# Down projection of twelve of sixteen token tiles by seven block products in place of eight

## Chip, cores and metric

One Trainium2 chip (trn2), all 8 cores. Every core runs the same program on its own 8,192 tokens and no core talks to another. The time is the device time of the slowest core in microseconds (us), the median of the runs.

## The reference

A decoder layer with two mixers side by side, and a gated feed-forward network behind it:

```python
proj = jnp.einsum('bsd,dc->bsc', x, w_in[l])
...
h = layer_norm(alpha * x + mix, ln1_g[l], ln1_b[l])
x = layer_norm(alpha * h + swiglu_ffn(h, w_gate_up[l], w_down[l]), ln2_g[l], ln2_b[l])

def swiglu_ffn(h, w_gate_up, w_down):
    gu = jnp.einsum('bsd,df->bsf', h, w_gate_up)
    gate, up = gu[..., :D_FF], gu[..., D_FF:]
    return jnp.einsum('bsf,fd->bsd', jax.nn.silu(gate) * up, w_down)
```

The model width is 1,024, the inner width D_FF is 2,816. What matters here is the last product, the down projection: the gated activations `a` (tokens x 2,816) times `w_down` (2,816 x 1,024).

## The kernel before, in words

A core's 8,192 tokens are 16 tiles (`mt` 0 to 15) of 512 tokens. The function `ffn` runs a tile in 34 slots. The first 22 (NJ) are gate and up: slot `j` makes 16 matmuls (lines L696 and L699), ScalarE takes the tanh of the gate (L708), and VectorE makes two passes (L710, L713), of which the second writes row block `j` of `a`, in bf16, to the tile `aT`. The other 12 slots are the down projection (L808): two halves of 512 output columns, each in chunks of four row blocks of `a` (`DN_GROUPS`, the last one of two). For each row block and each of four blocks of 128 tokens there is one matmul of 128x128 by 512 columns, accumulated in one PSUM bank per block of tokens: 22 x 4 x 2 = 176 matmuls a tile. At the end of a half VectorE adds the four banks to the residual `hr` (L821) and takes statistics for the layer norm (L231).

The work of the next tile's front part is laid into the slots by the table that `plan` makes: the projections v, p, s and u of the next tile in slots 0 to 11 (lines L472, L516, L570, L595), the output projection (L629) in slots 13, 15, 17 and 19, its layer norm (L246, L249, then the copy L652 by ScalarE) one slot behind each, and in the down slots 1, 2, 3 and 8 the transposes of the next tile's normalised `h` into `hT`. From tile 2 on these are DMA transposes issued by ScalarE; `hT` is what the gate and up matmuls read, so they start once the last of these is over. `run_slot` writes a slot's matmuls first and the work behind them after, so the table sets each engine's order. Every engine runs its own list in order and waits on semaphores.

Weights come through a ring of 7 buffers of 512 KB (`ring`), loaded by SyncE (SP). `issue_to` keeps the loads some six slots ahead: the load for a slot waits until TensorE is done with the slot seven before it. SP's list is in order too: what waits in it holds back all loads behind it. From the third tile on the weights are read as bf16 copies that the kernel has put into DRAM (`scr_gu`, `scr_dn`).

Two small float buffers matter as well: `gvr` takes the v projection (ScalarE's gelu L480, in slots 0 to 3), `t1r` the spatial gate's product. The reciprocal root of every layer norm is a one-column operation on GpSimd (POOL, L241), which VectorE's second pass (L249) waits for.

## Time and profile before

| | |
|---|---|
| time, median of 3 runs | 2447.12 us (2446.36, 2447.12, 2452.76) |
| profiled execution, span of the slowest core | 2443.1 us (the other cores from 2438.9) |
| what lies around the span | 4.0 us, if that execution took the median |
| TensorE (PE) busy | 2394.3 us, 98% |
| VectorE (DVE) busy | 1493.1 us, 61% |
| ScalarE (ACT) busy | 413.8 us, 17% |
| GpSimd (POOL) busy | 180.7 us, 7% |
| granted TensorE clock, mean of each core | 0.996 to 0.997 |

The profile is of one execution. A busy share is a mean over stages with different limits, so what a change in one stage is worth is read from that stage. A row such as `L808 PE MATMUL ps<-sb_ring,sb_aT 128*128 128x512 bf16` names the line of the kernel, the engine, the operation, the tile written and those read, the sizes and types. A bracket at the end of a row of the timeline tells how long the engine was idle before it and what it waited for. The profile has no row for the profiled execution's own device time, so its span is set beside the median of the runs.

### The profile page before, as it was taken

To read this page: it belongs to the slowest core of one execution; us is meant where nothing else is said; L and a number is where in the kernel's file an instruction comes from. 1 tells how busy PE (TensorE), PEld (TensorE's weight loads), DVE (VectorE), ACT (ScalarE), POOL (GpSimd) and SP (SyncE) were. 2 spreads that over 40 slices of the span, in tenths; PEclk is the share of its full clock that TensorE was granted. 3 is DMA by queue.
4 is the path that set the end of the run, shared out by engine and by line. 5 is a ranking of instruction groups with operands and counts; after the bars stand their busy time and mean duration, and the time that the engine had idled before them with its cause. 6 is when DMAs were issued, how large, how long until landed. Compare 5 with 4: busy or idle time off the path is not lost.

```text
span 2443.1 us, 33626 instructions; the slowest of 8 cores (2438.9 to 2443.1 us)
## 1 busy us (share of the span) xinstructions
PE 2394.3 (98%) x11221; PEld 1103.4 (45%) x11447; DVE 1493.1 (61%) x2360; ACT 413.8 (17%) x678; POOL 180.7 (7%) x333
## 2 busy tenths in 40 slices
...
GB/s 185 147 162 221 226 230 187 143 176 169 150 157 155 155 173 155 155 144 170 163 154 173 154 147 157 166 181 141 159 143 172 169 149 162 153 158 155 155 187 107
DMA packets 161529, 400.94 MB, mean 164 GB/s; under 512 B 66992, under 2 KB 67120, under 8 KB 159184
## 3 DMA queue, kind: packets, MB, share of 16 engines
...
q14 instruction: 74, 0.61, 0.1%
...
## 4 chain that ended last, share of the span: by engine, by line
PE 94%; DMA 3%; DVE 1%; issue 1%; POOL 0%; DVEq 0%; POOLq 0%; ACT 0%; SPq 0%; ACTq 0%
PE ps L696 24%; PE ps L699 24%; PE ps L808 22%; PE ps L629 8%; PE ps L516 4%; PE ps L595 4%; PE ps L472 4%; DMA sb_ring<-w_down 2%; DMA sb_ring<-wpT 1%; PE ps L570 1%; PE ps L441 0%; DMA scr_dn<-sb_ring 0%; PE ps L855 0%; DVE sb_lnst L231 0%; PE ps L889 0%
## 5 line engine op out<-in xcount | busy, mean ns | idle before, releaser
L696 PE MATMUL ps<-sb_hT,sb_ring 128*128 128x512 bf16 x2796 | 662.8, 380 | 2.3 <-ACT sb_hT L673 1.3
L699 PE MATMUL ps<-sb_hT,sb_ring 128*128 128x512 bf16 x2700 | 656.3, 379 | 6.0
L808 PE MATMUL ps<-sb_ring,sb_aT 128*128 128x512 bf16 x2643 | 584.6, 379 | 6.0 <-DMA sb_ring<-w_down 2.6
L696 PEld LDWEIGHTS ps<-sb_hT,sb_ring 128*128 128x128 bf16 x2816 | 275.5, 98 | 333.9 <-issue 3.7
L699 PEld LDWEIGHTS ps<-sb_hT,sb_ring 128*128 128x128 bf16 x2816 | 275.5, 98 | 332.3
L710 DVE SCALAR_TENSOR_TENSOR sb_silr<-sb_silr,ps 128x512 f32<-128x512 f32 x352 | 241.5, 686 | 274.1 <-ACT sb_silr L708 273.2
L808 PEld LDWEIGHTS ps<-sb_ring,sb_aT 128*128 128x128 bf16 x2704 | 263.9, 98 | 321.0 <-issue 5.1
L708 ACT ACTIVATE sb_silr<-ps 128x512 f32<-128x512 f32 x352 | 207.5, 594 | 867.3 <-PE ps L699 670.9
L821 DVE SCALAR_TENSOR_TENSOR sb_hr<-sb_hr,ps 128x512 f32<-128x512 f32 x120 | 74.4, 683 | 437.9 <-PE ps L808 437.9
L713 DVE SCALAR_TENSOR_TENSOR sb_aT<-sb_silr,ps 128x512 bf16<-128x512 f32 x352 | 242.0, 688 | 63.1 <-DVE sb_silr L710 61.5
L241 POOL TENSOR_TENSOR sb_lnst<-sb_lnst,sb_mhalf 128x1 f32<-128x1 f32 x191 | 111.7, 585 | 1697.9 <-DVE sb_lnst L238 1697.9
L629 PE MATMUL ps<-sb_wout,sb_mixT 128*128 128x512 bf16 x954 | 216.7, 379 | 0.4
L231 DVE BATCH_NORM_STATS2 sb_lnst<-sb_hr 128x6 f32<-128x512 f32 x254 | 171.1, 689 | 14.5 <-DVE sb_hr L638 0.9
L629 PEld LDWEIGHTS ps<-sb_wout,sb_mixT 128*128 128x128 bf16 x960 | 93.9, 98 | 113.3
L480 ACT ACTIVATE sb_gvr<-ps 128x512 f32<-128x512 f32 x60 | 35.8, 597 | 539.0 <-PE ps L472 516.2
L652 ACT ACTIVATE sb_hbr<-sb_hr 128x1024 bf16<-128x1024 f32 x64 | 67.7, 1057 | 321.8 <-DVE sb_hr L249 321.8
L516 PE MATMUL ps<-sb_xT,sb_wp 128*128 128x512 bf16 x478 | 112.6, 379 | 0.8 <-DVE sb_bias L411 0.6
L595 PE MATMUL ps<-sb_xT,sb_wu 128*128 128x512 bf16 x466 | 110.0, 379 | 0.7
L472 PE MATMUL ps<-sb_wv,sb_xT 128*128 128x512 bf16 x463 | 109.4, 379 | 0.1
L638 DVE SCALAR_TENSOR_TENSOR sb_hr<-sb_hr,ps 128x512 f32<-128x512 f32 x128 | 86.6, 677 | 20.7 <-PE ps L629 17.0
L249 DVE SCALAR_TENSOR_TENSOR sb_hr<-sb_hr,sb_lnst,sb_b1B 128x1024 f32<-128x1024 f32 x64 | 82.2, 1284 | 12.5 <-DVE sb_hr L246 12.5
L246 DVE SCALAR_TENSOR_TENSOR sb_hr<-sb_hr,sb_lnst,sb_g1B 128x1024 f32<-128x1024 f32 x64 | 81.8, 1279 | 0.0
...
## 6 DMA issues: line engine op xcount, KB each, us to landing
sb_ring<-scr_gu SPq DMA_DIRECT2D x315, 512.0 KB, 3.5
sb_ring<-scr_dn SPq DMA_DIRECT2D x144, 512.0 KB, 3.6
out<-sb_hr SPq DMA_DIRECT2D x62, 512.0 KB, 3.2
sb_hr<-x SPq DMA_DIRECT2D x61, 512.0 KB, 4.7
sb_ring<-w_gate_up POOLq DMA_DIRECT2D x37, 512.0 KB, 13.5
...
scr_gu<-sb_ring SPq DMA_DIRECT2D x22, 512.0 KB, 10.6
sb_ring<-w_down POOLq DMA_DIRECT2D x16, 512.0 KB, 16.5
```

Of the source, the lines that this page charges most:

```text
L231: S.task("dve", lambda v: v.bn_stats(out=lnst[:, r, 6 * c:6 * c + 6], in_=src), reads=[name], writes=[f"lnst{r}_{c}"])
L241: S.task("pool", lambda g: g.tensor_tensor(out=lnst[:, r, 15:16], in0=lnst[:, r, 14:15], in1=mhalf[:], op=ALU.pow), reads=[f"lnve{r}", "mh ...
L472: ins = t.matmul(ps[:, bk, :], lhsT=src[:, k, b * 128:(b + 1) * 128], rhs=wv[:, k, :], start=(k == 0), stop=(k == 7))
L516: ins = t.matmul(ps[:, bk, :], lhsT=wp[:, k, g * 128:(g + 1) * 128], rhs=src[:, k, :], start=(k == 0), stop=(k == 7))
L595: ins = t.matmul(ps[:, bk, :], lhsT=wu[:, k, h * 128:(h + 1) * 128], rhs=src[:, k, :], start=(k == 0), stop=(k == 7))
L629: ins = t.matmul(ps[:, b_, :], lhsT=mixT[:, k, b * 128:(b + 1) * 128], rhs=wout[:, k, n_ * 512:(n_ + 1) * 512], start=(k == 0), stop=(k == 7))
L696: ins = t.matmul(ps[:, bg, :], lhsT=ring[:, s, 256 * k:256 * k + 128], rhs=hT[:, k, :], start=(k == 0), stop=(k == 7))
L699: ins = t.matmul(ps[:, bu, :], lhsT=ring[:, s, 256 * k + 128:256 * k + 256], rhs=hT[:, k, :], start=(k == 0), stop=(k == 7))
L708: S.task("act", lambda a: a.activation(out=silr[:, q, :], in_=ps[:, bg, :], func=AF.Tanh, scale=0.5), excl=[bn(bg)], writes=[f"sil{q}"])
L710: S.task("dve", lambda v: v.scalar_tensor_tensor(out=silr[:, q, :], in0=silr[:, q, :], scalar=1.0, in1=ps[:, bg, :], op0=ALU.add, op1=ALU. ...
L713: S.task("dve", lambda v: v.scalar_tensor_tensor(out=aT[:, j, :], in0=silr[:, q, :], scalar=0.5, in1=ps[:, bu, :], op0=ALU.mult, op1=ALU.m ...
L808: ins = t.matmul(ps[:, bd[b], :], lhsT=aT[:, k, b * 128:(b + 1) * 128], rhs=ring[:, s, 512 * kk:512 * kk + 512], start=(k == 0), stop=(k = ...
```

## The change

For tiles 3 to 14 (`W_TILES`) the down projection is done as a product of 2x2 blocks with seven products (Strassen's scheme in Winograd's form). The activations are cut by tokens (the two blocks of 128 in each pair) and by row blocks (0 to 10, 11 to 21); the weights by row blocks and by output halves. Four sums of activation blocks (S1 to S4, `s1_make` to `s4_make`) are made by VectorE in every such tile, S1 in three pieces in slots 15, 19 and 22. S1, and S2 after it, stand in the memory of `gvr` and of half of `t1r` (now one tile `gt`), S3 and S4 in `aT` itself. Four sums of weight blocks (T1 to T4) are made once, in tile 2, in eleven steps: `t_load` reads one row block of all four weight blocks into half of `gt`, `t_make` makes four subtractions on GpSimd and stores the result to a new DRAM buffer `scr_t`. Each product has three slots of 4, 4 and 3 row blocks, and each row block two matmuls (one per pair of token blocks): 7 x 11 x 2 = 154 matmuls a tile in 21 slots, with 21 loads in place of 12. Sums that two results share are carried on by copying a PSUM bank into another one on ScalarE (`fork`), and the matmuls then go on accumulating there. P5 goes into two results, so it is added to `hr` twice: 12 additions a tile in place of 8. The chunks of the other four tiles are 4, 4, 3, 4, 4, 3 row blocks.

```diff
-DN_GROUPS = (4, 4, 4, 4, 4, 2)
+DN_GROUPS = (4, 4, 3, 4, 4, 3)
+DN_K0 = (0, 4, 8, 11, 15, 19)
+KH = NJ // 2
+W_TILES = range(3, NMT - 1)
+W_ORDER = ([(1, g) for g in range(3)] + [(5, g) for g in range(3)] + [(2, 0), (2, 1)] + [(6, g) for g in range(3)] +
+           [(2, 2)] + [(7, g) for g in range(3)] + [(3, g) for g in range(3)] + [(4, g) for g in range(3)])
...
         xT = sb("xT", [128, 8, 512], BF16)
-        gvr = sb("gvr", [128, 2, 512], F32)
+        gt = sb("gt", [128, 4, 512], F32)
...
+            if kind == "w" and a > 3:
+                nk, t = DN_GROUPS[g], T_PLACE[a]
+                return (ring[:, s, 0:512 * nk], None, scr_t[t, g, :, 0:nk, :].rearrange("p k c -> p (k c)"),
+                        [f"scrt{k}" for k in range(DN_K0[g], DN_K0[g] + nk)])
...
+        def t_load(k):
+            g, kk = place(k)
+            for h in range(2):
+                S.dma("sp", tg_v[:, k % 2, 2 * h:2 * h + 2, :], scr_dn[h, g::3, :, kk, :].rearrange("q p c -> p q c"),
+                      reads=[f"scrd{h}{g}", f"scrd{h}{g + 3}"], writes=[TG_N[k % 2][h]])
+
+        def t_make(k):
+            t = [tg_v[:, k % 2, f, :] for f in range(4)]
+            n0, n1 = TG_N[k % 2]
+            for o, x, y, rd, wr in ((0, 2, 0, n1, n0), (2, 3, 2, n1, n1), (3, 3, 0, n0, n1), (1, 1, 3, n1, n0)):
+                S.task("pool", lambda e, o=o, x=x, y=y: e.tensor_tensor(out=t[o], in0=t[x], in1=t[y], op=ALU.subtract),
+                       reads=[n0, n1], writes=[wr])
+            g, kk = place(k)
+            S.dma("sp", scr_t[:, g, :, kk, :].rearrange("f p c -> p f c"), tg_v[:, k % 2, :, :],
+                  reads=[n0, n1], writes=[f"scrt{k}"])
...
-                for b, s in enumerate((1, 2, 3, 8)):
+                for b, s in enumerate((2, 4, 5, 14) if mt in W_TILES else (1, 2, 3, 8)):
                     fill[NJ + s].append(it_t(m, b))
+            if mt in W_TILES:
+                for s, k0, k1 in ((15, 0, 4), (19, 4, 8), (NJ, 8, KH)):
+                    fill[s].insert(0, (None, lambda k0=k0, k1=k1: s1_make(k0, k1), 0))
+                fill[NJ].insert(1, (None, s3_make, 0))
+            if mt == W_TILES[0] - 1:
+                for k in range(KH):
+                    fill[11 + 2 * k].append((None, lambda k=k: t_load(k), 0))
+                    fill[13 + 2 * k].append((None, lambda k=k: t_make(k), 0))
             return fill
...
+        def s1_make(k0, k1):
+            S.task("dve", lambda v: v.tensor_tensor(out=s1_v[:, k0:k1], in0=a_part(7, k0, k1), in1=a_part(4, k0, k1),
+                                                    op=ALU.add),
+                   reads=a_names(7, k0, k1) + a_names(4, k0, k1), writes=S1_N)
+
+        def s3_make():
+            S.task("dve", lambda v: v.tensor_tensor(out=a_part(7, 0, KH), in0=a_part(1, 0, KH), in1=a_part(7, 0, KH),
+                                                    op=ALU.subtract),
+                   reads=a_names(1, 0, KH) + S1_N, writes=a_names(7, 0, KH))
+
+        def s2_make(q):
+            S.task("dve", lambda v: v.tensor_tensor(out=s1_v[:, :, q], in0=s1_v[:, :, q], in1=a_part(1, 0, KH)[:, :, q],
+                                                    op=ALU.subtract),
+                   reads=a_names(1, 0, KH) + S1_N, writes=S1_N)
+
+        def s4_make(q):
+            S.task("dve", lambda v: v.tensor_tensor(out=a_part(2, 0, KH)[:, :, q], in0=a_part(2, 0, KH)[:, :, q],
+                                                    in1=s1_v[:, :, q], op=ALU.subtract),
+                   reads=S1_N, writes=a_names(2, 0, KH))
+
...
+        def ffn_w(mt, fill, rs):
...
+            def fork(src, dst):
+                for q in range(2):
+                    S.task("act", lambda a, x=bk[src, q], y=bk[dst, q]: a.activation(
+                        out=ps[:, y, :], in_=ps[:, x, :], func=AF.Copy), excl=[bn(bk[src, q]), bn(bk[dst, q])])
...
+            REGION = {1: "x", 2: "x", 5: "e", 6: "y", 3: "y", 7: "z", 4: "w"}
+            SEEDS = {1: "y", 6: "z", 7: "w"}
+
+            def done(i):
+                if i in SEEDS:
+                    fork(REGION[i], SEEDS[i])
+                if i == 5:
+                    for q in range(2):
+                        s2_make(q)
+                    for q in range(2):
+                        evict(q, 0, 1, bk["e", q], ALPHA, False)
+                        evict(q, 1, 1, bk["e", q], ALPHA, False)
+                    free("e")
+                if i == 2:
+                    for q in range(2):
+                        s4_make(q)
+                    for q in range(2):
+                        evict(q, 0, 0, bk["x", q], ALPHA, False)
+                    free("x")
+                    for q in range(2):
...
+            for c, (i, g) in enumerate(W_ORDER):
...
+                    for q in range(2):
+                        first = i in (1, 5) and g == 0
+
+                        def f(t, q=q):
+                            for kk in range(DN_GROUPS[g]):
+                                k = DN_K0[g] + kk
+                                lhs = s1_v[:, k, q, :] if i in (5, 6) else a_part(i, k, k + 1)[:, 0, q, :]
+                                ins = t.matmul(ps[:, bk[r, q], :], lhsT=lhs, rhs=ring[:, s, 512 * kk:512 * kk + 512],
+                                               start=(first and kk == 0), stop=(last and kk == DN_GROUPS[g] - 1),
+                                               skip_group_check=True)
+                            return ins
+                        k0 = DN_K0[g]
+                        rd = S1_N if i in (5, 6) else a_names(i, k0, k0 + DN_GROUPS[g])
+                        S.task("pe", f, reads=[f"ring{s}"] + rd, writes=() if first else [bn(bk[r, q])],
+                               excl=[bn(bk[r, q])] if first else ())
+                    if last and i in SEEDS:
+                        for q in range(2):
+                            bk[SEEDS[i], q] = bank_seed()
+
+                run_slot(fill[NJ + c] + [(pe, (lambda i=i: done(i)) if last else None, 99)])
```

The name P1 to P7 stands for the products in `W_ORDER`, which is also their order: P1, P5, two slots of P2, P6, the last slot of P2, P7, P3, P4. The other pieces of the diff give every half of a row block of `aT` a name of its own for the waits, and mark PSUM banks that may be copied into.

How the change moves instructions is shown at three places. In the rows `x3` means three in a row, and a bracket names the semaphores that are waited for: `sem_` and an engine, or `dsem_` and a DMA queue.

First, VectorE at the end of the gate and up slots of tile 3. Before, from the layer norm in slot 20 to the additions of the first half (L246 and L249 are the norm's passes, L710 and L713 the passes of slots 20 and 21):

```order
L246 SCALAR_TENSOR_TENSOR sb_hr<-sb_hr,sb_lnst,sb_g1B 128x1024
L249 SCALAR_TENSOR_TENSOR sb_hr<-sb_hr,sb_lnst,sb_b1B 128x1024 [waits sem_dve,sem_pool]
L710 SCALAR_TENSOR_TENSOR sb_silr<-sb_silr,ps 128x512 [waits sem_act]
L713 SCALAR_TENSOR_TENSOR sb_aT<-sb_silr,ps 128x512 [waits sem_dve,sem_pe]
L710 SCALAR_TENSOR_TENSOR sb_silr<-sb_silr,ps 128x512 [waits sem_act]
L713 SCALAR_TENSOR_TENSOR sb_aT<-sb_silr,ps 128x512 [waits sem_dve,sem_pe]
L821 SCALAR_TENSOR_TENSOR sb_hr<-sb_hr,ps 128x512 [waits sem_pe]
```

Now, from slot 18's second pass over the output projection's first row, then from slot 21's passes on (L771 and L774 are L710 and L713, L698 is L638, L864 is S1, L869 S3, L874 S2, L893 an addition):

```order
L774 SCALAR_TENSOR_TENSOR sb_aT<-sb_silr,ps 128x512 [waits sem_dve,sem_pe]
L864 TENSOR_TENSOR sb_gt<-sb_aT 128x1024 [waits sem_dve]
L698 SCALAR_TENSOR_TENSOR sb_hr<-sb_hr,ps 128x512 [waits dsem_sp3,sem_pe]
...
L771 SCALAR_TENSOR_TENSOR sb_silr<-sb_silr,ps 128x512 [waits sem_act]
L774 SCALAR_TENSOR_TENSOR sb_aT<-sb_silr,ps 128x512 [waits sem_dve,sem_pe]
L864 TENSOR_TENSOR sb_gt<-sb_aT 128x768 [waits sem_dve]
L869 TENSOR_TENSOR sb_aT<-sb_aT 128x22x128 [waits sem_dve]
L874 TENSOR_TENSOR sb_gt<-sb_gt,sb_aT 128x11x128 [waits sem_pe]
L893 SCALAR_TENSOR_TENSOR sb_hr<-sb_hr,ps 128x512
```

A piece of S1 now stands ahead of the output projection's additions in slot 19 (and another one in slot 15), and the last piece behind slot 21's second pass.

Second, TensorE at the same place. Before, the first two chunks of the down projection:

```order
L808 MATMUL ps<-sb_ring,sb_aT 128x512 [waits dsem_sp2,sem_dve]
L808 MATMUL ps<-sb_ring,sb_aT 128x512 x15
L808 MATMUL ps<-sb_ring,sb_aT 128x512 [waits dsem_sp3]
L808 MATMUL ps<-sb_ring,sb_aT 128x512 x15
```

Now, the last slots of P1 (on `aT`) and the first of P5 (on `gt`, where S1 stands):

```order
L971 MATMUL ps<-sb_ring,sb_aT 128x512 [waits dsem_sp6]
L971 MATMUL ps<-sb_ring,sb_aT 128x512 x7
L971 MATMUL ps<-sb_ring,sb_aT 128x512 [waits dsem_sp7]
L971 MATMUL ps<-sb_ring,sb_aT 128x512 x5
L971 MATMUL ps<-sb_ring,sb_gt 128x512 [waits dsem_sp0,sem_dve]
```

Before, no matmul after the first waited for VectorE in the first chunks; now the 23rd of the stage does, for the last piece of S1.

Third, SP in tile 2 and ScalarE at the start of tile 3. Before, SP's list at the start of tile 2's down loads:

```order
L104 DMA sb_ring<-scr_gu 128x2048 [waits sem_pe,dsem_sp1]
L104 DMA sb_ring<-scr_dn 128x2048 [waits sem_pe,dsem_sp2]
L104 DMA sb_ring<-scr_dn 128x2048 [waits sem_pe,dsem_sp3]
```

Now (rows that write `scr_t` are the stores of `t_make`, rows that write `sb_gt` the loads of `t_load`), and below it ScalarE's list from the transposes of tile 2 into tile 3 (L540 is the gelu L480):

```order
L110 DMA sb_ring<-scr_gu 128x2048 [waits sem_pe,dsem_sp1]
L110 DMA sb_ring<-scr_dn 128x2048 [waits sem_pe,dsem_sp2]
L110 DMA scr_t<-sb_gt 128x4x512 [waits sem_pool,dsem_sp3]
L110 DMA sb_gt<-scr_dn 128x2x512 [waits dsem_sp6,dsem_sp4]
L110 DMA sb_gt<-scr_dn 128x2x512 [waits dsem_sp5]
L110 DMA sb_ring<-scr_dn 128x2048 [waits sem_pe]
...
L110 DMA_TRANSPOSE sb_hT<-sb_hbr 128x8x128 [waits sem_act] x4
L540 ACTIVATE sb_gt<-ps 128x512 [waits sem_pe,sem_pool,dsem_sp3]
L769 ACTIVATE sb_silr<-ps 128x512 [waits sem_pe,sem_dve]
```

Between the ring's loads SP now has a store that waits for GpSimd, and behind it the loads of the next step; and the first gelu of tile 3 waits for GpSimd and for a DMA of SP's queue.

## Rows read from the trace of the kernel before

**Rows 1.** The page, busy time of each engine and its share of the span

```profile
PE 2394.3 (98%) x11221; PEld 1103.4 (45%) x11447; DVE 1493.1 (61%) x2360; ACT 413.8 (17%) x678; POOL 180.7 (7%) x333
```

**Rows 2.** The page, the chain of waits that ended last, by engine

```profile
PE 94%; DMA 3%; DVE 1%; issue 1%; POOL 0%; DVEq 0%; POOLq 0%; ACT 0%; SPq 0%; ACTq 0%
```

**Rows 3.** Timeline of TensorE, one down stage and what follows (start, duration, engine, instruction)

```profile
1084.25 38.15 PE L808 MATMUL ps<-sb_ring,sb_aT 128*128 128x512 bf16 x172
1122.24 1.89 PE L472 MATMUL ps<-sb_wv,sb_xT 128*128 128x512 bf16 x8
```

**Rows 4.** Timeline of all engines, slots 17 to 21 of the same tile

```profile
1064.17 0.69 DVE L710 SCALAR_TENSOR_TENSOR sb_silr<-sb_silr,ps 128x512 f32<-128x512 f32 x1 [1.80 <-ACT sb_silr L708]
...
1075.04 0.69 DVE L710 SCALAR_TENSOR_TENSOR sb_silr<-sb_silr,ps 128x512 f32<-128x512 f32 x1 [1.80 <-ACT sb_silr L708]
...
1084.61 1.06 ACT L652 ACTIVATE sb_hbr<-sb_hr 128x1024 bf16<-128x1024 f32 x1 [6.40 <-DVE sb_hr L249]
```

**Rows 5.** Timeline at the start of the down stage, first and last of twelve tiles

```profile
636.09 5.13 PE L808 MATMUL ps<-sb_ring,sb_aT 128*128 128x512 bf16 x22
640.07 0.69 DVE L713 SCALAR_TENSOR_TENSOR sb_aT<-sb_silr,ps 128x512 bf16<-128x512 f32 x1 [0.17 <-DVE sb_silr L710]
...
2279.34 10.96 PE L808 MATMUL ps<-sb_ring,sb_aT 128*128 128x512 bf16 x49
2283.96 0.69 DVE L713 SCALAR_TENSOR_TENSOR sb_aT<-sb_silr,ps 128x512 bf16<-128x512 f32 x1 [0.17 <-DVE sb_silr L710]
```

**Rows 6.** Groups by line and shape, VectorE (count, busy us, mean ns, idle before)

```profile
L246 DVE SCALAR_TENSOR_TENSOR sb_hr<-sb_hr,sb_lnst,sb_g1B 128x1024 f32<-128x1024 f32 x64 | 81.8, 1279 | 0.0
L238 DVE TENSOR_SCALAR sb_lnst<-sb_lnst 128x1 f32<-128x1 f32 x191 | 29.4, 154 | 21.2 <-DVE sb_lnst L235 1.2
L545 DVE TENSOR_TENSOR sb_pB<-sb_pA 128x512 f32<-128x512 f32 x16 | 11.1, 692 | 1.7
L380 DVE COPY sb_xT<-ps 128x1024 bf16<-128x1024 bf16 x4 | 2.8, 692 | 9.9 <-PE ps L377 9.8
```

**Rows 7.** Groups by line and shape, ScalarE

```profile
L708 ACT ACTIVATE sb_silr<-ps 128x512 f32<-128x512 f32 x352 | 207.5, 594 | 867.3 <-PE ps L699 670.9 <-DVE sb_lnst L238 84.9 <-DVE sb_lnst L235 41.9
```

**Rows 8.** Groups by line and shape, GpSimd

```profile
L553 POOL TENSOR_TENSOR sb_pC<-sb_pA,sb_icf 128x16 f32<-128x16 f32 x8 | 5.9, 735 | 28.2 <-DVE sb_pA L545 28.2
L556 POOL TENSOR_TENSOR sb_mixT<-sb_pC,sb_xp 128x16 bf16<-128x16 f32 x16 | 4.1, 256 | 4.2 <-POOL sb_pC L553 4.0 <-ACT sb_gur L603 0.3
```

**Rows 9.** Timeline, tile 2 from slot 19 to the start of tile 3

```profile
482.73 0.55 POOL L241 TENSOR_TENSOR sb_lnst<-sb_lnst,sb_mhalf 128x1 f32<-128x1 f32 x1 [10.27 <-DVE sb_lnst L238]
486.71 38.15 PE L808 MATMUL ps<-sb_ring,sb_aT 128*128 128x512 bf16 x172
526.68 0.60 ACT L480 ACTIVATE sb_gvr<-ps 128x512 f32<-128x512 f32 x1 [37.81 <-PE ps L472]
```

**Rows 10.** DMA issues, 487 to 502 us (count, KB each, median us to landing)

```profile
sb_ring<-scr_dn SPq DMA_DIRECT2D x5, 512.0 KB, 4.3
```

**Rows 11.** Timeline of TensorE, gaps in the first 90 us (in brackets)

```profile
34.52 1.95 PE L423 MATMUL ps<-sb_aT,sb_ring 128*128 128x128 bf16 x32 [1.91 <-DMA sb_ring<-wpT]
...
82.33 0.61 PE L667 MATMUL ps<-sb_ident,sb_hbr 128*128 128x128 bf16 x8 [1.61 <-DVE sb_hr L246]
85.33 1.01 PE L667 MATMUL ps<-sb_ident,sb_hbr 128*128 128x128 bf16 x8 [2.40 <-DVE sb_lnst L238]
```

**Rows 12.** Windows (length, busy PE, PEld, DVE, ACT, POOL; clock, DMA share, GB/s)

```profile
83.40:90.30 6.90, 3.70 (x15) 1.82 (x16) 5.85 (x12) 2.71 (x3) 1.47 (x2) 0.51 0.66 161
```

**Rows 13.** Windows, a down stage of tile 1 and one with DMA transposes

```profile
363.00:374.00 11.00, 10.95 (x56) 5.10 (x55) 0.00 (x0) 1.02 (x1) 0.00 (x0) 1.00 1.00 353
1084.00:1104.00 20.00, 19.89 (x92) 9.11 (x93) 3.60 (x6) 2.03 (x3) 0.00 (x0) 1.00 0.98 177
```

**Rows 14.** DMA issues, 1091 to 1092 us

```profile
sb_ring<-scr_dn SPq DMA_DIRECT2D x1, 512.0 KB, 12.3
sb_hT<-sb_hbr ACTq DMA_TRANSPOSE x1, 14.2
```

More of the change, by code:

```diff
@@ L153, in build_nc @@
     scr_dn = nc.dram_tensor("scr_dn", [2, 6, 128, 4, 512], BF16, kind="Internal").ap()
+    scr_t = nc.dram_tensor("scr_t", [4, 3, 128, 4, 512], BF16, kind="Internal").ap()
     with ExitStack() as es:
@@ L210, in bank, with bank_seed @@
             free_banks.append(b)
+            whole[b] = True
             return b
         def bank_hold():
-            return free_banks.popleft()
+            b = free_banks.popleft()
+            whole[b] = True
+            return b
+        def bank_seed():
+            b = next(b for b in free_banks if whole[b])
+            free_banks.remove(b)
+            return b
         def bank_release(b):
@@ L293, in issue_to @@
                 else:
[L294 removed]
+                    S.dma("sp", dst, kept, reads=names, writes=[f"ring{s}"])
                 issued[0] += 1
@@ L453, in xs @@
             if mt == 1:
-                return aT[:, 0:8, :], [f"aT{i}" for i in range(8)]
+                return aT[:, 0:8, :], AT(*range(8))
             return xT[:], XT
@@ L749, in plan @@
         def plan(mt, ln2):
-            fill = [[] for _ in range(NS)]
+            fill = [[] for _ in range(len(slots[mt]))]
             for b, it in enumerate(ln2):
@@ new lines, in plan, with a_part, a_names @@
+            if mt == W_TILES[0] - 1:
+                for k in range(KH):
+                    fill[11 + 2 * k].append((None, lambda k=k: t_load(k), 0))
+                    fill[13 + 2 * k].append((None, lambda k=k: t_make(k), 0))
+            return fill
+        def a_part(i, k0, k1):
+            lo = 0 if i in (1, 7) else KH
+            return a_v[:, lo + k0:lo + k1, :, 1 if i in (4, 7) else 0, :]
+        def a_names(i, k0, k1):
+            lo = 0 if i in (1, 7) else KH
+            return [f"a{'B' if i in (4, 7) else 'A'}{lo + k}" for k in range(k0, k1)]
@@ L795, in ffn @@
             last = mt == NMT - 1
+            if mt in W_TILES:
+                ffn_w(mt, fill, rs)
+                return [it_ln2(mt, b, rs[b]) for b in range(4)]
             for c, (half, kg) in enumerate(chunks[:NG] if last else chunks):
-                issue_to(mt * NS + NJ + c + RING - 1, casts=False)
+                issue_to(START[mt] + NJ + c + RING - 1, casts=False)
                 if kg == 0:
```

152 lines of the change are left out of this document (112 added, 40 removed).

## The prediction

> **What bounds the kernel now.** I read the busy times first: TensorE is busy 98% of the span and no other engine over 61% [rows 1]. The chain of waits agrees: 94% of it is TensorE, 3% DMA [rows 2]. Then one down stage in TensorE's timeline: its first matmul starts at 1084.25, the next tile's first matmul at 1122.24 [rows 3]. That is 37.99 us for 176 matmuls, 0.2159 us each, with no room between. So a matmul taken away is worth 0.2159 us, if nothing else becomes late. Who might be late is read at the two ends of the stage. VectorE, though it is less busy, runs behind TensorE at the end of gate and up. The same first pass starts at 1064.17 and at 1075.04 in two rounds of two slots, each time after 1.80 us of waiting for ScalarE [rows 4]. ScalarE in its turn waits for VectorE's norm before its copy (1084.61, 6.40 us idle). This is one serial chain of VectorE and ScalarE, and what is put into it comes out at its end. The end is seen against the first down matmul: VectorE is through with the last row block of `a` 4.67 us after that matmul started in the first of twelve tiles (640.07 + 0.69 - 636.09), 5.31 us in the last [rows 5]. I take 4.8. Before the change that costs nothing, as the last row block is used last.
>
> **Removed.** 22 matmuls in each of 12 tiles: 264 x 0.2159 = **-57.0 us**. The sequence of matmuls confirms the count: 21 slots with 154 matmuls.
>
> **Added, S1 ahead of P5.** P1 needs only the first eleven row blocks, long finished. It lasts 22 x 0.2159 = 4.75 us, and then P5 needs all of S1, whose last piece comes behind slot 21's second pass. No addition of bf16 from bf16 is in the trace. By the f32 row it would cost 1.28 us for 1,024 elements, by the bf16 copy 0.69 for 1,024 [rows 6]; I take the second, whose types are those of S1. Less the 0.15 of a one-column operation [rows 6] this is 0.525 ns per element, so the last piece of 768 costs 0.56. An operation that needs the one just before it starts 0.17 later [rows 5]. The pieces in slots 15 and 19 each follow the pass that they need and stand in the chain, so each delays it by 0.69 + 0.17 = 0.86. S1 is ready 4.8 + 2 x 0.86 + 0.17 + 0.56 = 7.25 us after the stage's first matmul, and TensorE stands for 7.25 - 4.75 = 2.5 us: 12 x 2.5 = **+30 us**. Bounds: if the first two pieces found gaps, 4.8 + 0.73 - 4.75 = 0.8, or 9 us; by the f32 row 4.8 + 2 x 1.45 + 0.17 + 1.0 - 4.75 = 4.1, or 49 us.
>
> **Added at no cost, with its cover.** S3 (1.6 us) runs during P5. S2, two operations of 0.9, must be done in the 16 matmuls of P2, 3.45 us; by the f32 price it takes 3.5 and the cover is just gone. S4 is covered by P7's 4.75 us. The copies from bank to bank are priced by ScalarE's 0.59 for 512 columns out of PSUM [rows 7]; the tightest, after P6, has six matmuls (1.29 us) and its second bank is wanted 0.86 us later still. If a copy took twice that, P7 would wait some 0.3 us. The four extra additions fall where VectorE is idle in the down stage. Each DMA transpose now stands behind a copy in ScalarE's list, the last at about 22 us of a stage of 35.7; with the 14.2 us of rows 14 it lands at 36, and the next tile's gate needs it at 37.4 (one v projection of 1.7 later): covered by little.
>
> **Added, the weight sums in tile 2.** This is paid once, and SP's list makes it serial: loads of a step, four subtractions, the store (which waits for them), and only behind the store the next loads, with two ring loads after them. The trace has no GpSimd operation of 512 columns. It took 0.256 us for 16 [rows 8] where VectorE took 0.154 for one; scaled by that ratio, 1.66, the 0.69 of VectorE's 512-column addition [rows 6] gives 1.15. Ends: 0.69, and 2.3 if it is twice my value. The Trainium skill, GPSIMD Engine Reference, section 3.1, measured 4497 ns for a two-input f32 addition of 2,048 elements; a quarter, 1.12 us as an estimate, would leave the sum as it is. With 0.26 between dependent operations on GpSimd (rows 8, 4.0 us over 15) a step makes 4 x 1.15 + 3 x 0.26 = 5.4 us, and its loads land in 4.3 [rows 10]: some 10 us a step. Up to slot 21 a step has 10.4 us (two slots with an output projection, 32 + 16 matmuls), and GpSimd's last norm there is over at 483.3 [rows 9]. From there on two down slots last 6.9. Step 3 then ends at 488.7, 2 us into the down stage, and steps 4 to 10 at 12, 22, 32, 42, 52, 62 and 72 us after its start at 486.71. The ring's loads are held behind the stores: the eighth chunk of the stage, wanted at 22.4, is issued at 23 and lands at 27, and the same happens twice more: 4.6 + 3.5 + 3 = 11 us, and 0.5 in slot 1 of tile 3. Then the gelu of slot 0 (526.68 before, 40.0 into the stage [rows 9]) waits for the last store, at 75.5. TensorE runs on until the eight banks are full, to the gate of slot 2 at 61.7, and stands to 76.1: 14.4 us. Sum **+26 us**; with 0.69 a step takes 8 us and I get 10, with 2.3 some 53.
>
> **Added by the clock.** It fell to half (0.51 in the window) after waits of 1.61 and 2.40 us with 0.61 us of matmuls between, for 6.9 us [rows 11, 12]. It held after a single wait of 1.91 [rows 11]. Two of tile 2's waits are longer than 2.40 by far: 2 x 6.9/2 = **+7 us**. For the waits of 2.5 us before P5 the single 1.91 is nearer than the pair's 4.0, so 0, with an upper end of 12 x 3.4 = 41 us.
>
> **Sum.** -57.0 + 30 + 26 + 7 = +6 us on the span of 2443.1, which is 2449; with the 4.0 us between span and median (2447.12) the time is **2453 us**. The runs agree within some 0.3%, which is what a measurement can tell from no change: 7.3 us. So the forecast is: no change that can be told. Its own range is 2440 to 2466.
>
> **Rivals.**
> *The sums are hidden, faster.* If GpSimd takes 0.69 or less, or SP's loads land sooner, tile 2 costs 10 us and no clock: -57 + 30 + 10 = -17, 2430; with the lower S1 bound too, 2409. For it: 512 columns cost VectorE 0.69. Against: short operations are slower on GpSimd. Chance 0.27.
> *The clock falls at P5, slower.* It decides at a wait between 1.91 and 4.0 us at the end of P1. Half of the twelve falling adds 20 us, 2473; all of them 41, 2494. For it: 2.5 is over what the trace saw held. Chance 0.20.
> *The ring runs dry beside the transposes, slower.* A stage now needs 77 row blocks of 131 KB, 10.1 MB, in 35.7 us, 283 GB/s, and the best stretch of 11 us moved 353 at a share of 1.00 [rows 13]. In the 20 us with four transposes the share was 0.98 but only 177 GB/s moved: 3.5 MB, 10 us at 353, so four transposes cost 9.7 us of all DMA engines, 2.4 each. A load beside them took 12.3 us to land [rows 14]; six slots of 1.58 us give 9.5. If that holds in every tile: 2.8 x 12 = 34, 2487; I give it half in the mean, 2470. Against: 7.2 MB must come within the stage, 20.4 + 9.7 = 30 us, under 35.7, since six loads are there already; and only two of the transposes are now back to back. The Trainium skill, DMA: Bandwidth & Descriptors, section Latency and other measured facts, has 261 GB/s for a DMA transpose, an estimate of 1.0 us for one of ours; the trace disagrees, and by the Trainium skill this rival would be gone and the sum the same. Chance 0.12.
> *VectorE adds bf16 at the f32 rate, slower.* The S1 wait is then 4.1 us, +19: 2472. Chance 0.09.
> That leaves 0.32 for the forecast.
>
> **How the numbers follow.** Faster: 0.25 of the first rival and 0.06 of the forecast's lower end, 0.31. Within 0.3%: 0.21 of the forecast, 0.02 of the first rival, 0.04 of the others, 0.27. Slower: 0.05, 0.18, 0.11 and 0.08, 0.42. The range 2418 to 2480 leaves out the ends where two bounds meet and the clock falling nearly always, together about 0.2.
>
> **What would show it.** TensorE's timeline of a tile from 3 to 14 should have 154 matmuls and a gap of about 2.5 us after the 22nd, put down to VectorE's S1; stages of some 35.7 us in place of 38.0. Tile 2's ring loads should be late behind stores to `scr_t`, and a gap of over 10 us should stand in slot 2 of tile 3, with ScalarE's gelu waiting. The bf16 additions should be near 0.7 us for 1,024 elements, GpSimd's near 1.15. The forecast is wrong if there is no gap before P5, if the clock is at half after it, or if the waits in the stage are for `ring`.

## The result, and the profile after

The changed kernel took **2535.87 us** (median) where the kernel before took 2447.5 in the same session: a ratio of 1.0332, 95% interval 1.0316 to 1.0348, which is 81 us slower by the ratio and 88 by the medians. Two of the five runs, and the profiled execution of experiment 3, had one die at a lower clock: the ratio is of the other three runs (2525.4, 2525.73 and 2535.87 us, the last of them profiled), and the rows of experiment 3 are from the undisturbed die. The forecast was 2453, its range ended at 2480. The profiled execution's slowest core (core 6) spans 2534.3 us where before it was 2443.1, and the cores now differ by 45 us (2489.4 to 2534.3) where they differed by 4.

The page of the changed kernel, in the lines that answer to [rows 1] and [rows 2], and the costliest groups of the new matmuls (busy us, mean ns of one | idle time ahead of them and what ended it):

```profile
PE 2378.5 (94%) x10962; PEld 1084.2 (43%) x11183; DVE 1618.1 (64%) x2504; ACT 454.6 (18%) x750; POOL 237.0 (9%) x377
...
PE 68%; DVE 11%; DMA 11%; issue 4%; POOL 3%; ACT 1%; ACTq 1%; DVEq 0%; SPq 0%; POOLq 0%
...
L971 PE MATMUL ps<-sb_ring,sb_aT 128*128 128x512 bf16 x1294 | 305.4, 392 | 28.7 <-DMA sb_ring<-scr_t 27.4
...
L971 PE MATMUL ps<-sb_ring,sb_gt 128*128 128x512 bf16 x518 | 130.4, 408 | 46.4 <-DVE sb_gt L864 27.7
```

TensorE's share of the chain fell from 94% to 68%; DMA's rose from 3% to 11%. The matmuls of the seven products (L971) have mean times of 392 and 408 ns where a matmul at full clock has 379. So two things are lost there, waiting and clock. Who was waited for stands in the waits of core 6 (us in total, times, longest):

```profile
PE ps L971 <- DMA sb_ring<-scr_t: 45.5, 12, 9.6
POOL sb_gt L360 <- DMA sb_gt<-scr_dn: 45.5, 10, 9.0
...
PE ps L971 <- DVE sb_gt L864: 27.7, 12, 2.5
...
PE ps L1012 <- DMA sb_ring<-scr_dn: 20.2, 6, 7.4
...
PE ps L757 <- ACT sb_gt L540: 13.7, 1, 13.7
```

The third row is the predicted S1 gap, the fourth and fifth are tile 2 and slot 2 of tile 3. The first is a wait that the forecast put at nothing. TensorE's timeline of one stage, to be held against [rows 3]:

```profile
1138.31 4.91 PE L971 MATMUL ps<-sb_ring,sb_aT 128*128 128x512 bf16 x22
1145.39 6.60 PE L971 MATMUL ps<-sb_ring,sb_gt 128*128 128x512 bf16 x21 [2.17 <-DVE sb_gt L864]
1151.82 3.62 PE L971 MATMUL ps<-sb_ring,sb_aT 128*128 128x512 bf16 x16
1155.27 4.91 PE L971 MATMUL ps<-sb_ring,sb_gt 128*128 128x512 bf16 x21
1160.02 10.96 PE L971 MATMUL ps<-sb_ring,sb_aT 128*128 128x512 bf16 x49
1175.01 7.46 PE L971 MATMUL ps<-sb_ring,sb_aT 128*128 128x512 bf16 x22 [4.03 <-DMA sb_ring<-scr_t]
1182.31 1.03 PE L532 MATMUL ps<-sb_wv,sb_xT 128*128 128x512 bf16 x4
```

The stage takes 44.00 us, six more than before, though it has 22 matmuls fewer. P1 (22 matmuls) has 4.91 us; P5, behind the S1 gap, has as many and takes 6.60; P4, behind the ring wait, 7.46. That is the clock, in windows of TensorE's timeline (us, busy times by engine, then PEclk, the granted clock, DMA share, GB/s):

```profile
1145.00:1152.00 7.00, 6.56 (x22) 2.71 (x24) 1.86 (x2) 0.00 (x0) 0.00 (x0) 0.76 1.14 284
1152.00:1160.00 8.00, 7.95 (x37) 3.63 (x37) 4.35 (x6) 0.31 (x1) 0.00 (x0) 1.00 0.93 303
...
1175.00:1182.00 7.00, 6.99 (x21) 2.71 (x22) 0.07 (x1) 0.00 (x0) 0.00 (x0) 0.63 0.99 380
```

Right behind either wait the granted clock goes down to the lower level, 1.2 GHz, for part of the window, and is back at 2.4 between. The same stage in the DMA view (queue q1 carries the weights, q10 the transposes; share of 16 engines; us from issue to landing):

```profile
DMA packets 7060, 10.76 MB, mean 245 GB/s; under 512 B 4534, under 2 KB 4534, under 8 KB 7057
...
q1 hardware_dynamic: 2833, 9.68, 79.1%
q10 hardware_dynamic: 4224, 1.05, 19.6%
...
sb_ring<-scr_t SPq DMA_DIRECT2D x6, 512.0 KB, 6.9
```

In 44 us the weights took 79.1% and the transposes 19.6% of all DMA engines: 34.8 + 8.6 = 43.4 us, 99% of the stage. Such a share is the time that packets took. Before, the two rows for the 38 us of a stage were:

```profile
q1 hardware_dynamic: 1600, 5.57, 52.5%
q10 hardware_dynamic: 4224, 1.05, 21.7%
```

In the piece from 1160 to 1175 us, with the last transpose:

```profile
sb_ring<-scr_t SPq DMA_DIRECT2D x2, 512.0 KB, 12.9
...
sb_ring<-scr_t SPq DMA_DIRECT2D x1, 384.0 KB, 12.0
sb_hT<-sb_hbr ACTq DMA_TRANSPOSE x1, 13.5
```

Loads that land 12 to 13 us after their issue are late for a ring that reaches 9.5 us ahead.

**Where the time went, on core 6.** Removed 57.0 us. S1 gaps +27.7. Ring waits in the twelve stages +45.5. Half clock in them: a matmul at half clock lasts 634 ns in place of 379, so means of 392 and 408 over 1,320 and 528 matmuls are (13 x 1320 + 29 x 528)/255 = 127 such matmuls, 0.216 us more each, +27. Tile 2 and the start of tile 3: the stage (up to the next tile's first gate matmul) 67.5 us for 39.9 before, tile 3's gate and up 126.2 for 109.5, together +44.3. Sum +88, of 91.2 between the two spans; the rest lies in the twelve stages too (up to tile 2's first down matmul the two kernels differ by 0.7 us) and is not told apart.

Lengths of stages from here on run from TensorE's last gate-and-up matmul to the next tile's first gate matmul; they hold one v projection and are 1.9 us longer than by [rows 3], so 39.9 us before. They are given for tiles up to 13, as no projection follows tile 14.

### The profile page after: what moved, and what is told of

Its sections match the earlier page's. It is cut to its first block, busy times and chain, and to the rows that moved or that the text cites. A ratio compares the mean times of both kernels' runs of the same rounds, so it can differ in the third digit from the quotient of the medians.

```text
span 2534.3 us, 34312 instructions; the slowest of 8 cores (2489.4 to 2534.3 us)
## 1 busy us (share of the span) xinstructions
PE 2378.5 (94%) x10962; PEld 1084.2 (43%) x11183; DVE 1618.1 (64%) x2504; ACT 454.6 (18%) x750; POOL 237.0 (9%) x377
## 4 chain that ended last, share of the span: by engine, by line
PE 68%; DVE 11%; DMA 11%; issue 4%; POOL 3%; ACT 1%; ACTq 1%; DVEq 0%; SPq 0%; POOLq 0%
PE ps L757 19%; PE ps L760 18%; PE ps L971 11%; DMA sb_ring<-scr_t 6%; PE ps L689 5%; PE ps L576 4%; PE ps L655 4%; PE ps L532 4%; PE ps L1012 2%; POOL sb_gt L360 2%; DVE sb_silr L771 2%; DMA sb_gt<-scr_dn 2%; DVE sb_hr L263 2%; DVE sb_hr L266 2%; DVE sb_aT L774 2%
## 5 line engine op out<-in xcount | busy, mean ns | idle before, releaser
L757 PE MATMUL ps<-sb_hT,sb_ring 128*128 128x512 bf16 x2774 | 663.9, 380 | 17.4 <-ACT sb_gt L540 13.7
L771 DVE SCALAR_TENSOR_TENSOR sb_silr<-sb_silr,ps 128x512 f32<-128x512 f32 x352 | 241.5, 686 | 319.4 <-ACT sb_silr L769 319.0
L971 PE MATMUL ps<-sb_ring,sb_aT 128*128 128x512 bf16 x1294 | 305.4, 392 | 28.7 <-DMA sb_ring<-scr_t 27.4
L774 DVE SCALAR_TENSOR_TENSOR sb_aT<-sb_silr,ps 128x512 bf16<-128x512 f32 x352 | 242.2, 688 | 63.1 <-DVE sb_silr L771 58.6
L971 PEld LDWEIGHTS ps<-sb_ring,sb_aT 128*128 128x128 bf16 x1320 | 132.2, 101 | 196.8 <-issue 52.9
L971 PE MATMUL ps<-sb_ring,sb_gt 128*128 128x512 bf16 x518 | 130.4, 408 | 46.4 <-DVE sb_gt L864 27.7
L1012 PE MATMUL ps<-sb_ring,sb_aT 128*128 128x512 bf16 x575 | 134.7, 391 | 24.1 <-DMA sb_ring<-scr_dn 20.2
L893 DVE SCALAR_TENSOR_TENSOR sb_hr<-sb_hr,ps 128x512 f32<-128x512 f32 x144 | 95.3, 685 | 83.9 <-PE ps L971 71.5
L971 PEld LDWEIGHTS ps<-sb_ring,sb_gt 128*128 128x128 bf16 x528 | 53.6, 103 | 120.4 <-issue 68.6
L698 DVE SCALAR_TENSOR_TENSOR sb_hr<-sb_hr,ps 128x512 f32<-128x512 f32 x128 | 86.6, 676 | 20.7 <-PE ps L689 17.0
```

The source lines that it names most:

```text
L757: ins = t.matmul(ps[:, bg, :], lhsT=ring[:, s, 256 * k:256 * k + 128], rhs=hT[:, k, :], start=(k == 0), stop=(k == 7))
L771: S.task("dve", lambda v: v.scalar_tensor_tensor(out=silr[:, q, :], in0=silr[:, q, :], scalar=1.0, in1=ps[:, bg, :], op0=ALU.add, op1=ALU. ...
L774: S.task("dve", lambda v: v.scalar_tensor_tensor(out=aT[:, j, :], in0=silr[:, q, :], scalar=0.5, in1=ps[:, bu, :], op0=ALU.mult, op1=ALU.m ...
L971: ins = t.matmul(ps[:, bk[r, q], :], lhsT=lhs, rhs=ring[:, s, 512 * kk:512 * kk + 512], start=(first and kk == 0), stop=(last and kk == DN ...
L1012: ins = t.matmul(ps[:, bd[b], :], lhsT=aT[:, k, b * 128:(b + 1) * 128], rhs=ring[:, s, 512 * kk:512 * kk + 512], start=(k == 0), stop=(k = ...
```

## The experiments

The theory after the result: the DMA engines cannot bring the weights of seven products and four transposes through in the length of a stage; ring waits and half clock follow. It is called theory D in the expectations. Its rivals: the waits are independent and add up; the weights alone are too much; the transposes alone are.

**1. Transposes left out.**

```diff
-for b, s in enumerate((2, 4, 5, 14) if mt in W_TILES else (1, 2, 3, 8)):
+for b, s in enumerate(() if mt in W_TILES else (1, 2, 3, 8)):
```

> Left out: the 48 DMA transposes in the down stages of tiles 3 to 14, so tiles 4 to 15 read an old hT. Theory D: with them go 9.7 us of all DMA engines per stage; the waits for the ring in P3, P7 and P4 and the half clock behind them vanish, the twelve stages are 37.5 us each on every core (35.1 and the S1 gap), the time is 2536 - 74 = 2462 on the slowest core, and the cores differ by under 10 us. Rival H (the weights alone are too much, 7/4 of the bytes of before on eight cores at once): the stages stay at 39 to 50 us with waits for scr_t, the time above 2505.

Measured: 2463.24 us, ratio 1.0072 (1.0052 to 1.0092). The cores lie within 8.6 us. No wait for `scr_t` is left; core 4's stages are 37.3 to 37.6 us, two of them 39.3 and 39.5. The matmuls from `aT` are back at full clock (a group of its page), and the DMA view of a 36 us stage has one queue less:

```profile
L971 PE MATMUL ps<-sb_ring,sb_aT 128*128 128x512 bf16 x1294 | 289.4, 379 | 1.4
```

```profile
q1 hardware_dynamic: 2869, 9.74, 84.2%
```

The weights alone fit: 84.2% of 36 is 30.3 us. So rival H is out. None of the eight cores waits for the ring in the twelve stages.

**2. Half of the weights left out.** The first try was spoiled by its own edit: it gave a new value to the variable that limits how far SP may load ahead, and SP ran through eight tiles of loads with TensorE standing.

```diff
+if slots[mt][i][0] == "w":
+    n = DN_GROUPS[slots[mt][i][2]] // 2 * 512
+    dst, kept = dst[:, 0:n], kept[:, 0:n]
```

> Left out: about half of each weight load of the seven products (5 of 11 row blocks; the rest of the slot is what was there before), the transposes stay. Theory D: a stage then moves 4.6 MB and four transposes, some 13 + 9.7 = 23 us of DMA in 35 us; no waits for the ring, stages of 37.5, the time near 2462. Rival T (a load beside a transpose lands late whatever its size, 12 us against 9.5 us of ring): waits of 1 to 5 us stay at the end of the stages, the time above 2500.

Measured: 3018.52 us, ratio 1.2332. It says nothing on the theories, but its stretch of 410 us with loads and nothing else, on eight cores at once (302 to 315 GB/s each), is a measurement by itself; core 4:

```profile
DMA packets 49516, 128.94 MB, mean 314 GB/s; under 512 B 5503, under 2 KB 12671, under 8 KB 49510
...
q1 hardware_dynamic: 49510, 128.89, 98.1%
```

At 314 GB/s the 10.1 MB of a stage are 32 us. With another name for the variable (`cols` for `n`):

> Left out: about half of each weight load of the seven products (5 of 11 row blocks; the rest of the slot holds what was there before); order and waits of all loads as in the changed kernel, the transposes stay. Theory D (DMA time of weights and transposes together): a stage then moves 4.6 MB, some 13 us at 353 GB/s, and four transposes, 9.7: 23 us in 35; no waits for the ring, stages of 37.5, the time near 2465. Rival T (a load beside a transpose lands late whatever its size, 12 us against 9.5 us of ring): waits of 1 to 5 us stay at the end of the stages, the time above 2500.

Measured: 2467.60 us, ratio 1.0102 (1.0074 to 1.0130). Stages of core 4: 37.5 to 37.8 us, three of 39.5. No wait for `scr_t` is left. Its DMA view of a stage of 35.5 us:

```profile
q1 hardware_dynamic: 2782, 5.58, 56.2%
q10 hardware_dynamic: 4224, 1.05, 19.2%
...
sb_hT<-sb_hbr ACTq DMA_TRANSPOSE x4, 4.4
```

The same four transposes now land in 4.4 us and hurt nobody: rival T is out too. It is the bytes that count, as the loads have about as many packets as in the changed kernel's stage (2,782 against 2,833). Neither the weights nor the transposes are too much; the sum is, which is 56 + 19% here and 99% in the changed kernel. The two parts do not simply add: apart they take 30.3 us (experiment 1) and 19.2% of 35.5, 6.8 us, 37.1 in sum, which is already over the 35.7 forecast for a stage; together they take 34.8 + 8.6 = 43.4. So the packets of both are slower beside each other.

**3. The S1 gap, while the ring still binds.** P5's first two slots do not need S1's last piece; with a name for each piece they no longer wait for it.

```diff
-       writes=S1_N)
+       writes=[f"s1_{k0}"] + (S1_N if k0 == 0 else []))
...
-rd = S1_N if i in (5, 6) else ...
+rd = S1_N + [f"s1_{k0}"] if i in (5, 6) else ...
```

> Edit: P5 waits only for the pieces of S1 that its slot reads, so the last piece has 16 matmuls (3.45 us) more. Theory D (the twelve stages are held by the DMA engines: 10.1 MB of weights and four transposes do not get through in 35.7 us): the gap of 2.1 to 2.5 us after the 22nd matmul goes, but the loads now have so much less time, so the waits for the ring near the end of the stage grow by most of it; the time falls by under 12 us, to some 2530. Rival W (the waits simply add up, each by itself): 12 x 2.3 = 27 us come back, 2509.

Measured: a ratio of 1.038 (1.0355 to 1.0405), 2536.48 us in the fastest run: nothing came back. Against the changed kernel's 1.0332 (1.0316 to 1.0348) the time is rather some 12 us longer, which neither the theory nor the rival had. On cores 0 to 3 the gap is gone, and the waits for the ring are 67 to 78 us where the changed kernel has 23 to 36, and 27 of gap. The waits of core 1 (50.0 + 19.9, where the changed kernel has 22.9), and one stage of it:

```profile
PE ps L972 <- DMA sb_ring<-scr_t: 50.0, 21, 6.0
...
PE ps L972 <- DMA sb_ring<-scr_dn: 19.9, 9, 3.4
```

```profile
1124.10 4.91 PE L972 MATMUL ps<-sb_ring,sb_aT 128*128 128x512 bf16 x22
1128.85 4.91 PE L972 MATMUL ps<-sb_ring,sb_gt 128*128 128x512 bf16 x22
...
1158.68 6.90 PE L972 MATMUL ps<-sb_ring,sb_aT 128*128 128x512 bf16 x22 [5.93 <-DMA sb_ring<-scr_t]
```

P5 follows P1 at once, and the loads, which had lived on the gap, are late by more. Rival W is out: in this kernel the waits do not add up.

**4. Tile 2: the stores out of SP's list.**

```diff
-S.dma("sp", scr_t[:, g, :, kk, :]...
+S.dma("pool", scr_t[:, g, :, kk, :]...
```

> Edit: the eleven stores of the weight sums are issued from GpSimd's list in place of SP's. Theory (as in the prediction: SP stands at each store, and the ring's loads behind it): the ring waits in tile 2's down stage (some 20 us on core 6) go, GpSimd's steps end earlier, and the wait of 13.7 us of ScalarE's gelu in tile 3 shrinks below 5; tile 2's stage falls from 67 to about 42 us, the time by 30 to 40 us, to some 2500. Rival (the DMA engines are full there, or GpSimd's 5 us for a step is too slow): the stage stays over 60 us, the time over 2525.

Measured: 2500.30 us, ratio 1.0209 (1.0167 to 1.0250). Tile 2's stage fell from 66 to 68 us to 50 to 55, so SP's list was over half of the 27.6 us by which the stage had grown, though not all: three or four short ring waits are left in it, 7 to 10 us in sum. That the time is the forecast one is partly luck. The stage gave some 15 us; another 16, in the mean of the eight cores, came in the twelve stages, which the edit does not touch and whose ring waits were 21 us in place of 32. Why is not shown. The gelu did not get its share on any core (11.1 to 16.1 us, where the changed kernel has 11.9 to 13.7; core 6):

```profile
PE ps L757 <- ACT sb_gt L540: 11.1, 1, 11.1
```

**5. The sums over two tiles.** They move into the upper slots of tiles 2 and 3, and the seven products begin with tile 4.

```diff
-W_TILES = range(3, NMT - 1)
+W_TILES = range(4, NMT - 1)
...
-if mt == W_TILES[0] - 1:
-    for k in range(KH):
+if mt in (2, 3):
+    for k in range(6) if mt == 2 else range(6, KH):
+        j = k if mt == 2 else k - 6
...
```

(with the loads and sums at slots 11 + 2j and 13 + 2j, and the stores as in 4)

> Edit: seven products from tile 4 on; six steps of the weight sums in slots 11 to 23 of tile 2, five in tile 3, stores from GpSimd's list. Theory: eleven steps of 10 us fit where two slots last 10.4, so the 44 us of tile 2 and tile 3's gelu go, and one tile fewer that runs dry takes 4 more off: 2536 - 48 = 2488, with the stages of tiles 4 to 14 as uneven as before. Rival: a step does not fit beside the other traffic there and the loads are late in both tiles: over 2500.

Measured: 2485.07 us, ratio 1.0160 (1.0130 to 1.0190), 3 us from the theory. The term on tile 2 is mostly gone: its stage and tile 3's gate and up are 41 us shorter on the slowest core (core 4) than on core 6 of the changed kernel, of 44. The closeness is luck beyond that: tile 3's stage is 15 us longer, where the theory had it 4 shorter, and the stages of tiles 4 to 14 are 20 us shorter in sum, where it had no change. They stay uneven, 37.5 to 49.4 us on cores 4 and 5. Tile 3's took 55 to 56 us there: TensorE waits for `hT` at its end, 7.8 and 14.1 us (run best_pe4 below has the same wait).

**6. Transposes by TensorE.** First alone, in tiles 3 to 14; then with 3 and 5 together, for one (`b in (3,)`) or for all four transposes of a stage. The first was run last, and its expectation uses the numbers of the run with all four.

```diff
-return (pe, post, 1) if mt < 3 else (None, by_dma, 0)
+return (pe, post, 1) if mt < 3 or (mt - 1 in W_TILES and b in (0, 1, 2, 3)) else (None, by_dma, 0)
```

> Edit: the changed kernel with only the transposes in tiles 3 to 14 made by TensorE and copied by ScalarE; tile 2 and the S1 gap as they are. Theory D: no_transposes and the price of the transposes on TensorE: in best_pe4 the twelve stages without gap took 37.0 where 35.1 is the products alone, 1.9 a tile; 2463 + 12 x 1.9 = 2486. Rival (it was the hT data, or the leaving out itself, not DMA): the ring waits stay, 2510 or more.

Measured: 2475.90 us, ratio 1.0125 (1.0108 to 1.0142). The stages of tiles 3 to 13 are 38.6 to 39.2 us on core 4, and on no core does one wait for the ring. It was the DMA transposes, and not that in 1 something had been left out. About half of the 10 us under the expectation are S1 gaps: 20.2 us in sum here and 25.5 in 1, as eight of TensorE's transposes stand within P1 and give S1 their 0.44 us (7 has the rows).

> Edit: as best_pe4, but only the last of the four transposes (slot 14) by TensorE, the three early ones by DMA. If only the late transpose starves the ring (the waits in the changed kernel lie at 32 to 38 us): 2446.5 - 52 + 11 x 0.94 + 3 = 2408. If the sum of the DMA work decides (S1 by pieces alone moved the waits to 17 to 25 us, beside the three early ones): waits stay there, three transposes at 2.4 us of all engines; some 3 us a stage and the clock, 2450 or more.

Measured: 2481.31 us, ratio 1.0133 (1.0111 to 1.0155). The second case: with the S1 gap gone, three DMA transposes are enough to starve the ring (core 0; in P6, the last slot of P2 and P7, from 16 us into the stage on):

```profile
PE ps L973 <- DMA sb_ring<-scr_dn: 28.0, 8, 5.1
...
PE ps L973 <- DMA sb_ring<-scr_t: 20.4, 12, 4.9
```

> Edit: two_tiles, S1 by pieces, and all four transposes of the eleven stages by TensorE with a copy by ScalarE (as tiles 0 to 2 have them). Theory D: no DMA transposes, no waits for the ring, and with S1 by pieces no gap before P5: 2446.5 - 11 x 4.75 + 11 x 4 x 0.94 (32 transposes of 0.117) + 3 = 2439. Rival: the TensorE transposes wait for ScalarE, VectorE's norm or a bank, or the weights alone run the ring dry once the S1 gap is gone: 2455 or more.

Measured: 2428.14 us, ratio 0.9931 (0.9916 to 0.9945): faster than both kernels. Tiles 4 to 13 have stages of 37.0 us on all eight cores, without a single wait. The 11 us under the expectation are two misses: it took 0.94 us for eight transposes where 7 shows 0.44, 22 us too many, and it had no wait in tile 3. Tile 3 keeps its DMA transposes and its weight sums, and there TensorE waits once (core 2; 7 to 11 us on six others, none on core 5):

```profile
PE ps L758 <- DMA sb_hT<-sb_hbr: 17.9, 1, 17.9
```

**7. No DMA transpose at all, and the S1 gap by itself.** The line above becomes `return pe, post, 1`.

> Edit: best_pe4 with the transposes of tiles 2 and 3 by TensorE too, so no DMA transpose is left. In best_pe4 tile 3's down stage took 54 to 58 us, its four DMA transposes took 24 to 34 us to land beside the weight sums' loads and stores, and TensorE stood up to 17.9 us for hT. Theory D: the stage is as tile 1's, 41.7, so 2428 - 15 = 2413. Rival: GpSimd's or SP's part of the weight sums holds tile 3, not the transposes: 2425 or more.

Measured: **2420.13 us**, ratio 0.9893 (0.9879 to 0.9908), the best of all. Tile 3's stage is 44.4. The expected 2413 was missed by 7: tiles 2 and 3 keep a gap of 2.3 us each. The page shows a kernel that is bound by TensorE again:

```profile
PE 2370.2 (98%) x11392; PEld 1104.5 (46%) x11621; DVE 1611.2 (67%) x2492; ACT 500.9 (21%) x796; POOL 252.3 (10%) x388
...
PE 92%; DVE 3%; DMA 2%; issue 2%; POOL 0%; ACT 0%; DVEq 0%; POOLq 0%; ACTq 0%
```

The price of the transposes stands in TensorE's timeline: the first eight of a stage, within P1, hold it up from 1093.34 to 1093.79, 0.45 us; the next eight take 0.44.

```profile
1089.89 3.62 PE L973 MATMUL ps<-sb_ring,sb_aT 128*128 128x512 bf16 x16
1093.34 0.61 PE L729 MATMUL ps<-sb_ident,sb_hbr 128*128 128x128 bf16 x8
1093.79 1.46 PE L973 MATMUL ps<-sb_ring,sb_aT 128*128 128x512 bf16 x6
```

The same kernel with the change of 3 taken back:

> Edit: best_all_pe with S1 waited for as a whole again, as in the changed kernel. With no DMA transpose the ring does not bind, so here the gap before P5 should cost its own size: 11 x 2.2 = 24 us, and 1.7 us more where 3.4 us of half clock follow it (about one tile in four): 24 to 29 us over best_all_pe. Rival (the gap costs nothing of itself, as s1_names on the changed kernel would have it): under 8 us. Rival (each gap brings a fall of 6.9 us): 24 + 38 = 62 us.

Measured: 2439.36 us, ratio 0.9970 (0.9958 to 0.9982), 19.2 us over the kernel without gap. The waits of TensorE for S1:

```profile
PE ps L972 <- DVE sb_gt L865: 18.2, 11, 1.8
```

Eleven gaps of 18.2 us in sum cost 19.2. So a gap costs its own size where nothing else binds, and nothing where the ring does. The expectation of 2.2 us each was too high: here they are 1.5 to 1.8, of which the eight transposes within P1 explain 0.44, and stages of 38.6 to 39.0 against 37.0 show no half clock behind them.

## Why the prediction was wrong, step by step

**Removed, 57.0: right.** Without S1 gap and ring waits a stage of best_all_pe has 37.0 us; less 32 transposes on TensorE (0.44 us for eight, 1.8 in all) that is 35.2, and 39.9 - 35.2 = 4.7 a tile, as forecast.

**S1 gap, +30: right, the mechanism too.** 27.7 on core 6, 2.2 to 2.5 each. The prices of VectorE and ScalarE were right to the hundredth (mean ns of one; GpSimd's row is for tile 2 below):

```profile
L360 POOL TENSOR_TENSOR sb_gt<-sb_gt 128x512 bf16<-128x512 bf16 x44 | 57.0, 1296 | 50.2 <-DMA sb_gt<-scr_dn 45.5
...
L905 ACT ACTIVATE ps<-ps 128x512 f32<-128x512 f32 x72 | 41.9, 582 | 271.7 <-PE ps L971 215.7 <-DVE sb_lnst L248 53.8
...
L874 DVE TENSOR_TENSOR sb_gt<-sb_gt,sb_aT 128x1408 bf16<-128x1408 bf16 x24 | 21.4, 892 | 52.5 <-PE ps L971 51.3
...
L864 DVE TENSOR_TENSOR sb_gt<-sb_aT 128x1024 bf16<-128x1024 bf16 x24 | 16.6, 692 | 2.9 <-DVE sb_aT L774 0.5
...
L864 DVE TENSOR_TENSOR sb_gt<-sb_aT 128x768 bf16<-128x768 bf16 x12 | 6.7, 558 | 1.2
```

Forecast were 0.69 and 0.56 for S1's pieces, 0.9 for S2's, 0.59 for a copy from bank to bank. The rival of bf16 at the f32 rate is out.

**Added at no cost, with its cover: right for S2, S3, S4, the copies and additions.** TensorE waits for none of them.

**Tile 2, +26 and +7 of clock: mechanism right, size too small.** Measured 44.3 on core 6: ring waits 20.2 where 11.6 were forecast, the gelu 13.7 where 14.4 were, and some 10 of half clock for 7. GpSimd's operation took 1.30 us in the mean where I had 1.15. The Trainium skill's figure for f32, GPSIMD Engine Reference, section 3.1, gave 1.12 as an estimate; the trace has more. But in the down stage a step's four took 5.0 us where 5.4 were forecast, so this is not the mis-sized term (steps 3 and 4 on GpSimd; tile 2's down stage starts at 487.43):

```profile
487.57 6.62 POOL L360 TENSOR_TENSOR sb_gt<-sb_gt 128x512 bf16<-128x512 bf16 x4 [1.09 <-DMA sb_gt<-scr_dn]
503.23 5.03 POOL L360 TENSOR_TENSOR sb_gt<-sb_gt 128x512 bf16<-128x512 bf16 x4 [9.04 <-DMA sb_gt<-scr_dn]
```

Mis-sized were the start and the loads' landing. Step 3 ended 6.8 us into the stage where I had 2. Behind it I took 4.3 us for the loads [rows 10], but step 4 stood 9.0 us for them, in the stretch of tile 2's own four DMA transposes, and the later steps 5.6 to 6.2. Experiment 4 shows SP's list to be some 15 of the 27.6 us by which the stage grew; experiment 5, in which the rest goes too, moves the sums as well and does not part the causes.

**The ring, nothing: the step that failed.** It is the sentence in the third rival that "7.2 MB must come within the stage, 20.4 + 9.7 = 30 us, under 35.7, since six loads are there already". Two of its numbers do not hold. Six loads are there at the start, but as many of the next tile are issued before the end, and share the queue: 9.68 MB of weights moved in the stage shown, not 7.2. This alone tips the sum: at 353 GB/s it is 27.4 + 9.7 = 37 us, over 35.7. And 353 GB/s [rows 13] was the best 11 us of one core; with loads alone on eight cores it is 314, in the stage 278 (9.68 MB in 34.8 us). With these the same sum gives 32 us for 10.1 MB at 314 GB/s, and 8.6 for the transposes: 41 us, over 35.7. So the rival at 0.12 was the case that came. Its own price, 2.8 x 12 = 34 us, was below the 45.5 measured and had no half clock behind the waits; halving it "in the mean" hid it further. Experiments 1, 2 and 6 show it from three sides. Two of the prediction's own signs of being wrong came with it: waits for `ring` in the stage, and half clock after the gap before P5.

The Trainium skill's rule that stood beside it (DMA: Bandwidth & Descriptors, section Latency and other measured facts, 261 GB/s for a DMA transpose) would have taken this rival away. The runs side with the row: four transposes of 1.05 MB took 8.6 us of all engines, 122 GB/s, and leaving them out gave 73 us back. The Trainium skill, HBM Reference, section Specifications (TRN2), gives a core some 358 GB/s when both cores of a domain stream; the trace has 314, and an estimate by 358 would still have been 28 + 8.6 = 37 us, over the stage.

**The clock at P5, nothing: wrong in part.** On core 6 six of the twelve P5 took 6.57 to 6.60 us in place of 4.91, right behind gaps of 2.16 to 2.51 us; in the other six, behind gaps as long, the clock held. That is 6 x 1.7 = 10 us. The second rival had 3.4 us for a fall; a fall of 1.7 is half of it. On all eight cores the clock fell in 40 of 96. The other 17 of the 27 us at half clock, by difference, stand behind ring waits, a term that the forecast did not have because it had no ring waits.

**The sum.** The parts that I had, -57 + 28 + 44, would be +15. The other 73 are the ring (45.5), the clock behind it (17) and the clock at P5 (10). With this the slowest core decides: the waits for the ring differ from core to core (37.8 to 46.7 us a stage on core 7, 37.5 to 49.7 on core 6), and the time is that of the worst.

**Left open.** Why a load's packets were slow in some stretches (170 GB/s from 1160 to 1175 us, with the engines 83% busy on q1) is not told apart: the DMA engines themselves, or memory that the cores share. Only the sum of both loads on them was tested, and not whether the whole stage's sum decides or the stretch around the transposes: with three transposes (best_pe1) TensorE already waits 16 us into a stage. A larger ring, which would part the two, was not tried.
